# Inverse levels with a unit diagonal, gated attention inside them, and another order at the end of the mixer

## What was changed

The level masks now include the diagonal, and the identity is added once to the masked matrices, so a level's product is already the new X or XT. ScalarE copies it whole where VectorE added before. The product for XT goes to banks 3 and 4 from the second level on. Branch D's key transposes, scores, chunk contributions and output are issued after levels 1 to 4, the last Z unit in level 5, with D's head products, squares and copies on ScalarE. The branches reach the output projection in the order D, C, A, B (before: C, B, D, A), with other banks; the rows of `w_out` are stored in that order. Score products use half the rows (one head each), and the convolution's mean and variance come after branch A's output. `two(b)` and `four(b)` are a bank seen as 2x256 and 4x128. The diff is cut to its core.

```diff
-Y_CHUNK = (4, 2, 6, 0)
-
-PROJ = (0, 1, 5, 6)
+Y_CHUNK = (6, 4, 0, 2)
+
+PROJ = (3, 5, 0, 4)
...
-    put("lvl", np.stack(lv, 1).astype(np.float32))
+    put("lvl", np.stack([m | (r == q) for m in lv], 1).astype(np.float32))
...
+                def level(l):
+                    k, n = LEVELS * L + l, (LEVELS - 2) * L + l - 1
+                    for g in range(2):
+                        part = slice(4 * g, 4 * g + 4)
+                        if 0 < l < LEVELS - 1:
+                            e.wait_ge(sem("C_px"), 2 * n + g + 1)
+                            act(X[:, part, :], four(5 + g), ACT.Copy).then_inc(sem("C_xs"), 1)
+                        e.wait_ge(sem("C_p"), 2 * k + g + 1)
+                        act(XT[:, part, :], four((5 if l == 0 else 3) + g), ACT.Copy).then_inc(sem("C_x"), 1)
...
+                z_evac(L, 17)
+                hi(e, unit(L, 22))
                 e.wait_ge(sem("D_cum"), L + 1)
                 act(eb, cumd, ACT.Exp, scale=1.0 / 16).then_inc(sem("D_exp"), 1)
...
+                hi(e, unit(L, 23))
+                e.wait_ge(sem("D_qd"), L + 1)
+                for q in range(4):
+                    ins = act(qx[:, q, :], qd, ACT.Copy, scale=C("head32", q, q + 1))
+                ins.then_inc(sem("D_qx"), 1)
+                e.wait_ge(sem("D_ktr"), L + 1)
+                act(kltok, bank[2][:, 0:S].rearrange("p (t c) -> p t c", t=T), ACT.Copy).then_inc(sem("D_ktok"), 1)
+
+                level(2)
+                z_evac(L, 19)
+                square_A(0)
+                hi(e, unit(L, 24))
+
+                level(3)
+                z_evac(L, 20)
+                hi(e, unit(L, 25))
+
+                level(4)
                 z_evac(L, 21)
+                square_A(1)
+                tables(SET_SILU)
+                act(ogD, ogD, ACT.Silu).then_inc(sem("D_silu"), 1)
+                tables(SET_LN_EXP)
+                e.wait_ge(sem("D_o"), L + 1)
+                act(sqD, two(2), ACT.Square).then_inc(sem("D_sq"), 1)
+                act(oD, two(2), ACT.Copy).then_inc(sem("D_oc"), 1)
+                hi(e, unit(L, 26))
...
+                e.wait_ge(sem("C_xc"), L + 1)
+                act(yc2, yC, ACT.Square).then_inc(sem("C_sq2"), 1)
+                softmax(0)
+                e.wait_ge(sem("C_var"), L + 1)
+                act(yc2, two(2), ACT.Ln, bias=C("eps", 1, 2)).then_inc(sem("C_ln"), 1)
+                e.wait_ge(sem("C_ln"), L + 1)
+                act(yc2, yc2, ACT.Exp, scale=-0.5).then_inc(sem("C_rs"), 1)
+                softmax(1)
+                y_high(L, 1, "y_C")
+                for n, b in enumerate((1, 6, 7)):
...
-
-                for n, b in enumerate((2, 3, 4)):
-                    e.wait_ge(sem("A_tr"), 3 * L + n + 1)
-                    act(pt[:, 4 * n:4 * n + 4, :], bank[b][:, :].rearrange("p (a c) -> p a c", a=4), ACT.Copy)\
-                        .then_inc(sem("A_pt"), 1)
+                y_high(L, 2, "A_pv")
+
+                e.wait_ge(sem("B_var"), L + 1)
+                act(sqB, two(2), ACT.Ln, bias=C("eps", 2, 3)).then_inc(sem("B_ln"), 1)
+                e.wait_ge(sem("B_ln"), L + 1)
+                act(sqB, sqB, ACT.Exp, scale=-0.5).then_inc(sem("B_rs"), 1)
+                tables(SET_SILU)
+                e.wait_ge(sem("B_norm"), L + 1)
+                for i in range(PAIRS):
+                    ins = act(yT[:, 2 + i, :], acc[:, i, :], ACT.Silu, scale=V(L, "conv_g", i),
...
+                    if l == 0:
+                        zs_upto(L, 17, 18)
+                    if l == LEVELS - 1:
+                        zs_upto(L, 22, 24, (0,))
                     for g in range(2):
                         e.wait_ge(sem("C_m1s"), 2 * k + g + 1)
...
+                        if l > 0:
+                            e.wait_ge(sem("C_x"), 2 * (k - 1) + g + 1)
+                        for n in range(4 * g, 4 * g + 4):
+                            if 0 < l < LEVELS - 1:
+                                ins = mm(bank[5 + g][:, (n % 4) * P:(n % 4 + 1) * P], XT[:, n, :], mats[:, n, 2, :],
+                                         start=True, stop=True)
...
+                            o = bank[(5 if l == 0 else 3) + g][:, (n % 4) * P:(n % 4 + 1) * P]
...
+                    if 0 < l < LEVELS - 1:
                         zs_upto(L, 17 + l, 18 + l)
+                    if l == 1:
+                        e.wait_ge(sem("D_qd"), L + 1)
+                        for t in range(T):
+                            ins = e.transpose(bank[2][:, t * P:(t + 1) * P], kl[:, t * P:(t + 1) * P], ident)
+                        ins.then_inc(sem("D_ktr"), 1)
+                    elif l == 2:
+                        e.wait_ge(sem("D_qx"), L + 1)
+                        e.wait_ge(sem("D_ktok"), L + 1)
+                        for t in range(T):
+                            mm(bank[(2, 7)[t]][:, :], kd[:, t * P:(t + 1) * P], qx[:, :, t * P:(t + 1) * P],
+                               start=True, stop=True).then_inc(sem("D_att"), 1)
+                    elif l == 3:
+                        e.wait_ge(sem("D_atts"), T * (L + 1))
+                        for c in range(NCH - 1):
+                            rows = slice((c % 2) * HD, (c % 2 + 1) * HD)
+                            mm(con_D(c), kltok[rows, c // 2, :], vD[rows, c // 2, :], start=True, stop=True,
+                               skip_group_check=True).then_inc(sem("D_con"), 1)
+                    elif l == 4:
+                        e.wait_ge(sem("D_st"), (NCH - 1) * (L + 1))
+                        for i in range(PAIRS):
+                            o = bank[2][:, i * S:(i + 1) * S]
+                            for t in range(T):
+                                for m in range(2):
+                                    hh = 2 * i + m
+                                    mm(o[m * HD:(m + 1) * HD, t * P:(t + 1) * P], vD[:, t, hh * HD:(hh + 1) * HD],
+                                       attD(t)[:, hh, :], start=i == 0 and t == 0, stop=False, skip_group_check=True)
+                            for c in range(1, NCH):
+                                tok = slice(c * CHUNK, (c + 1) * CHUNK)
+                                ins = mm(o[:, tok], SD[:, c - 1, i * P:(i + 1) * P], qd[:, tok], start=False,
+                                         stop=c == NCH - 1, skip_group_check=True)
+                        ins.then_inc(sem("D_o"), 1)
+
+                for n in range(2):
+                    e.wait_ge(sem("A_sq"), 2 * L + n + 1)
+                    e.wait_ge(sem("z_out"), Z_UNITS * L + UA0 + 4)
+                    mm(bank[(1, 6)[n]][:, :], blk, sqA[n], start=True, stop=True).then_inc(sem("A_ms"), 1)
+                zs_upto(L, 22, 24, (1,))
...
+                scores(0)
+                e.wait_ge(sem("C_oc"), L + 1)
+                mm(bank[2][:, :], blk, yC, start=True, stop=True).then_inc(sem("C_mean"), 1)
+                scores(1)
+                e.wait_ge(sem("C_sq2"), L + 1)
+                mm(bank[2][:, :], blk, yc2, start=True, stop=True).then_inc(sem("C_var"), 1)
+                project(L, 0)
+                e.wait_ge(sem("A_p"), T * L + 1)
+                turn_p(0, 1)
+                e.wait_ge(sem("A_p"), T * (L + 1))
+                turn_p(1, 6)
+                turn_p(2, 7)
                 project(L, 1)
...
+                ins.then_inc(sem("A_pv"), 1)
+                e.wait_ge(sem("B_acc"), L + 1)
+                e.wait_ge(sem("C_ln"), L + 1)
+                mm(bank[2][:, :], blk, acc, start=True, stop=True).then_inc(sem("B_mean"), 1)
+                e.wait_ge(sem("B_xc"), L + 1)
+                mm(bank[2][:, :], blk, sqB, start=True, stop=True).then_inc(sem("B_var"), 1)
                 project(L, 2)
                 project(L, 3)
...
+                for g in range(2):
+                    e.wait_ge(sem("C_mats"), 8 * L + 4 * g + 4)
+                    tt(mats[:, 4 * g:4 * g + 4, 0, :], mats[:, 4 * g:4 * g + 4, 0, :], over4(ident), ALU.add)\
+                        .then_inc(sem("C_ai"), 1)
...
-                        tt(mats[:, 4 * g:4 * g + 4, 2, :], bank[3 + g][:, :].rearrange("p (a c) -> p a c", a=4),
+                        part = slice(4 * g, 4 * g + 4)
+                        tt(X[:, part, :] if l == 0 else mats[:, part, 2, :],
+                           bank[3 + g][:, :].rearrange("p (a c) -> p a c", a=4),
                            over4(C("lvl", l * P, (l + 1) * P)), ALU.mult).then_inc(sem("C_m1s"), 1)
...
-                        for q in range(4):
-                            ins = ts(qx[:, q, :], qd, C("head32", q, q + 1), None, ALU.mult)
-                        ins.then_inc(sem("D_qx"), 1)
-                    los(L, HELD + 13 + l, HELD + 14 + l)
...
+                    elif l == 3:
+                        for t in range(T):
+                            e.wait_ge(sem("D_att"), T * L + t + 1)
+                            tt(attD(t), four((2, 7)[t]), over4(C("mask_g", P, 2 * P)), ALU.mult)\
+                                .then_inc(sem("D_atts"), 1)
```

(154 more changed lines are left out.)

280 lines of the change are left out of this document (70 added, 210 removed).

## The computation

```python
for layer in range(DEPTH):
    xn = _rms_norm(h, mix_norm_g[layer])
    za, zb, zc, zd = _split(xn @ w_in[layer], SEGMENTS)
    ya = _mixer_dilated(za, ...)   # A: attention, RMS-normed q and k, softmax over a biased, masked score
    yb = _mixer_conv(zb, ...)      # B: 31-tap convolution, layer norm, SiLU
    yc = _mixer_rwkv7(zc, ...)     # C: delta rule; in chunks of 64 it needs inverses of unit triangular matrices
    yd = _mixer_gla(zd, ...)       # D: gated linear attention in chunks of 64, RMS norm, gate
    h = h + jnp.concatenate([ya, yb, yc, yd], axis=-1) @ w_out[layer]
    hn = _rms_norm(h, ffn_norm_g[layer])
    h = h + (_swiglu(hn, ...) if layer % 2 == 0 else _moe(hn, ...))   # 8 experts, the best 2 for each token
```

## Baseline

| what | value |
|---|---|
| median of 3 runs | 1461.94 us (1460.48 to 1465.41) |
| the profiled execution: its time, its span | 1463.79 us, 1461.9 us |
| TensorE busy | 1366.0 us, 93% |
| VectorE busy | 1128.0 us, 77% |
| ScalarE busy | 896.3 us, 61% |
| GpSimd busy | 178.6 us, 12% |
| mean granted TensorE clock | 0.971 |
| HBM read | 352.69 MB, 243 GB/s over the span |
| chain that ended last | TensorE 86%, VectorE 10%, ScalarE 2% of the span |

### One profiled run, no edit

The page is one execution under the profiler, slowest core; times in us unless marked ns, Lnnn a source line. Parts: engine busy times, 40 slices in busy tenths (PEclk is TensorE's granted clock), DMA queues, the critical chain, the costliest instruction groups (busy, mean ns, idle before and its releaser), DMA issues.

```text
span 1461.9 us, 22113 instructions
## 1 busy us (share of the span) xinstructions
PE 1366.0 (93%) x7094; PEld 1141.9 (78%) x7094; DVE 1128.0 (77%) x1363; ACT 896.3 (61%) x1214; POOL 178.6 (12%) x139
## 2 busy tenths in 40 slices
PE   7978879999989788889999999999999999999996
PEld 6878668888878785678878788788788787887884
DVE  5687656555466876569899898898998998988986
ACT  5521254444355212547877787778778777878774
POOL 0199300000001993000000000000000000000000
PEclk9999989999999999879999999999999999999998
DMA  9312225555442122249999999899999899998995
GB/s 322 113 58 71 69 107 179 185 182 188 143 142 89 58 75 71 101 138 349 347 333 347 353 336 340 330 372 332 338 356 347 328 357 351 329 350 318 375 334 204
DMA packets 97523, 355.25 MB, mean 243 GB/s; under 512 B 10960, under 2 KB 11360, under 8 KB 97344
## 3 DMA queue, kind: packets, MB, share of 16 engines
q1 hardware_dynamic: 97104, 352.99, 66.6%
q0 software_dynamic: 368, 1.57, 0.3%
HBM read 352.69 MB, written 1.84 MB: 243 GB/s over the span
## 4 chain that ended last, share of the span: by engine, by line
PE 86%; DVE 10%; ACT 2%; issue 1%; DMA 0%; SPq 0%; DVEq 0%; ACTq 0%
PE bank L771 72%; PE bank L1130 2%; DVE wlo L362 2%; PE bank L1080 2%; PE bank L907 1%; PE bank L900 1%; PE bank L1141 1%; PE bank L763 1%; DVE arena L1367 1%; DVE arena L1411 1%; PE bank L890 0%; PE bank L1200 0%; DVE arena L1392 0%; DVE xsq L1263 0%; ACT xsq L480 0%
## 5 line engine op out<-in xcount | busy, mean ns | idle before, releaser
L362 DVE TENSOR_TENSOR wlo<-raw,whi 128x1024 fp32r<-128x1024 f32 x464 | 568.6, 1247 | 85.5 <-ACT whi L357 80.6
L357 ACT ACTIVATE whi<-raw 128x1024 fp32r<-128x1024 f32 x464 | 488.3, 1059 | 171.2 <-DMA raw<-in_wst 83.7
L771 PE MATMUL bank<-whi,xhi 128*128 128x512 f32 (+1 forms) x1008 | 403.6, 400 | 3.2 <-DVE xlo L1292 1.7
L771 PE MATMUL bank<-whi,xlo 128*128 128x512 f32 (+1 forms) x1008 | 389.5, 386 | 0.0
L771 PE MATMUL bank<-wlo,xhi 128*128 128x512 f32 (+1 forms) x1008 | 387.5, 384 | 0.0
L362 DVE TENSOR_TENSOR wlo<-arena,whi 128x1024 fp32r<-128x1024 f32 x200 | 243.8, 1223 | 76.2 <-ACT whi L357 73.8
L357 ACT ACTIVATE whi<-arena 128x1024 fp32r<-128x1024 f32 x200 | 210.5, 1057 | 66.8 <-PE bank L771 59.3
L771 PEld LDWEIGHTS bank<-whi,xhi 128*128 128x128 f32 x1008 | 190.5, 189 | 41.0 <-issue 2.9
L771 PEld LDWEIGHTS bank<-whi,xlo 128*128 128x128 f32 x1008 | 190.2, 189 | 39.5
L771 PEld LDWEIGHTS bank<-wlo,xhi 128*128 128x128 f32 x1008 | 191.1, 190 | 36.1 <-issue 1.9
L771 PE MATMUL bank<-whi,hthi 128*128 128x512 f32 x440 | 174.8, 397 | 8.9 <-DVE htlo L1552 8.9
(11 more groups left out here) (269 smaller groups left out, 1325.1 us busy)
## 6 DMA issues: line engine op xcount, KB each, us to landing
raw<-in_wst SPq DMA_DIRECT2D x464, 512.0 KB, 5.2
arena<-in_wst SPq DMA_DIRECT2D x200, 512.0 KB, 5.0
con<-in_cons SPq DMA_DIRECT2D x1, 1414.0 KB, 10.8
h<-in_x SPq DMA_DIRECT2D x1, 1024.0 KB, 4.9
out_h<-h SPq DMA_DIRECT2D x1, 1024.0 KB, 5.2
lor<-in_lora SPq DMA_DIRECT2D x1, 768.0 KB, 12.0
ext_dram<-arena POOLq DMA_DIRECT2D x1, 768.0 KB, 6.8
bias<-ext_dram POOLq DMA_DIRECT2D x1, 512.0 KB, 5.6
```

Of the source, the lines that this page charges most:

```text
L357: e.activation(whi[:, n % HELD, :], landing(n), ACT.Copy).then_inc(sem("w_high"), 1)
L362: e.tensor_tensor(wlo[:, n % HELD, :], landing(n), whi[:, n % HELD, :].bitcast(F32), ALU.subtract).then_inc(sem("w_split"), 1)
L771: ins = mm(out_, a, b, start=start and n == 0, stop=stop_ and n == 2, skip_group_check=True)
```

## Expected

TensorE, busiest in the mixers but alternating with VectorE, was taken as the bound; 7 us from the levels plus 7 from the tail less about 3 of new waits gave 11 per layer, 22 in two: 1440 us, range 1428 to 1454.

## On the chip

New time over old: 0.9714, so faster.

The changed kernel takes 1419.85 us in the median of six runs, the kernel before 1461.99 us; the ratio is 0.9714, with a 95% interval of 0.9691 to 0.9737. It is 42 us faster. The forecast was 1440 us with a range of 1428 to 1454 us: the direction was right, the gain was nearly twice the one forecast and outside the range. The profiled execution took 1426.52 us, 6.7 us above the median, so the traces explain 37.2 us of span; for the rest there is no trace.

The account below looks back on a forecast made before the run.

Parts of the forecast that it names:

- a new wait of over 2 us in each level: Levels: ScalarE's in-order copies behind a weight copy delay twelve levels, eating the gain; 1468 us, chance of slower 0.07.
- New waits: Gated attention's normalisation in the state chain, last copies, convolution's mean and variance: about 3 us cost per layer, an estimate.
- the levels' term: Levels: of TensorE's 9.2 us wait per layer for VectorE's mask product, 7 us expected back.
- The tail's term: Tail, 568 to 592 us: the 4.7 us wait for oD's square and most low-clock cost go, together 7 us.
- A second term: Outside the two mixers: the rest of the program should only start earlier; no gain counted.

## Afterwards

### Why it gained 42 us, and why 22 were forecast

**The main cause.** TensorE's time in a mixer was lost in two places, in the six levels of the matrix inverse and in the tail behind branch C's result, and the change uses one to pay for the other. In the levels VectorE was the bound: with its additions alone replaced by ScalarE's copies the levels of the first mixer take 44.4 us instead of 56.7. That room alone brought nothing (1464.38 us, ratio 1.0007), because work behind the levels also waited for GpSimd, whose convolution ended near 159 us whether the levels ended early or late. The change fills the room with gated attention, the last projection unit and branch A's mean squares. The levels of the first mixer stay as long as they were (56.7 and 56.9 us), and the tail falls from 57.2 to 32.4 us. An estimate shows the trade: with the low clock's share taken off (one less the granted clock, which is the share of full speed that TensorE was given, times the stage), TensorE's work in the tail falls by 13.9 us (48.4 less 5.1, then 29.4), and the levels take up 13.8 us (45.7 less 5.1, then 54.4) with 8.5 us of idle time and 5.1 us of lost clock that they had. In the tail another 5.8 us of idle time and 5.1 us of lost clock are gone.

The same is seen against a kernel with the relieved levels and the freed tail but that work still in the tail (1453.09 us): the levels are 13.6 us longer (43.3 to 56.9) and the tail is 26.5 us shorter (58.9 to 32.4). TensorE's busy time in the levels rises by 12.8 us, so there it fills room almost one for one. In the tail it stood with waits and a low clock: busy falls by 18.5 us, of which the clock (0.91 of 58.9 us to 1.00) is an estimated 5.3 us, and idle from 11.0 to 3.0 us. This kernel has another order of the branches and score products on all rows, so not all of the 26.5 us is the moved work.

Each half was undone alone. With VectorE making the copies again, the head products still on ScalarE, the kernel takes 1443.81 us (0.9879 against 0.9714, 24 us lost); with gated attention behind the levels it takes 1440.15 us (0.9840, 18 to 20 us lost). In both the tail stays at 32.4 us and the levels' stage grows from 56.9 to 65.4 and 65.3 us.

**Point by point.** The forecast expected 7 us back of the 9.2 us that TensorE waits for VectorE in the levels. The wait is 2.5 us in both mixers, and the levels' idle time falls by 8.5 and 8.3 us, so this held for the idle time. That VectorE set that wait held too: without the additions alone the levels take 44.4 us. What its head products were worth by themselves was not measured.

The forecast feared that ScalarE, serving in order, would make a new wait of over 2 us in each level. That did not happen: no wait of TensorE in the levels is put down to ScalarE.

New waits were to cost about 3 us per layer. They came to 5.4 us: 1.7 us at the convolution's variance, which was named, and 3.7 us ahead of the levels, where the two additions of the identity delay a weight split. That stage went from 16.6 to 20.6 us in the first mixer and from 15.7 to 20.6 us in the second; this price was not named.

**The step that failed** is the levels' term: it counted 7 us per layer for the wait and nothing for the low clock behind that wait. The levels gave 13.6 us of idle time and lost clock in the first mixer (8.5 and 5.1) and 9.8 us in the second (8.3, and 1.6 from 0.94 of 55.2 us to 0.97 of 58.5 us), 11.7 in the mean. The clock was in sight, 0.79 in a stretch of the levels that the forecast itself read, and entered no term. The tail's term, 7 us for one wait and the low clock of one 24 us stretch, was near in the mean but not in each mixer: without the work that moved, idle time and lost clock fell by 10.9 us in the first and 5.2 us in the second.

A second term was put at nothing: the rest of the program was only to start earlier. Over the four stages of both mixers the two layers gave 31.6 us, where 22 were forecast; the levels' 4.7 us too few, twice, are nearly all of the difference, as the other misses nearly cancel. Another 5.6 us of the traces lie outside these stages, where the mean clock differs as well. For the last 4.9 of the 42.1 us between the medians there is no trace. By the stages alone the time would have been 1430 us, inside the range; what took it out of the range is in these last two parts, and their cause stays open. Over the whole profiled executions TensorE's idle time fell by 22.9 us (95.9 to 73.0) and its lost clock by an estimated 16.8 us (0.971 of 1461.9 us, 0.982 of 1424.7 us); the forecast's sum has 17.4 and 5.2 us of them.

Of TensorE's clock the traces show this. In the first mixer of the kernel before TensorE stands idle for 4.5 us, up to 96.4 us. The granted clock is 0.68 from 94 to 96 us and 0.50, 1.2 of 2.4 GHz, from 96 to 100 us; with TensorE busy from 96.4 us on, it is 1.00 again from 102 us. The Trainium skill, "TensorE: Matmul & The Clock Gate", What's actually happening, says that the gate's setting follows how busy the array has recently been; the trace agrees with it there. What the clock is worth by itself is only partly settled. With the waits filled by idle products the levels became 4.0 us shorter in the first mixer at 1.00 instead of 0.91, yet the whole kernel won only 3.7 us (0.9975) at a mean clock of 0.986, as high as the changed kernel's (0.980 to 0.985). A wait of 2.0 us for GpSimd's squares stands in its tail, so the convolution was at least a part of what bound it next. Idle products with the convolution freed were not tried.

**The bound that the forecast did not see** is GpSimd. It is busy 12% of the span, but 53.5 of 56.7 us in the levels, and in the kernel before TensorE's program had the key and query squares and branch B's mean from it ahead of most of the tail. The trace before shows no wait for it, since branch C's result came only 4 us before the convolution ended. Freeing the tail from it alone gave 1468.64 us (1.0026); with the levels relieved as well it gave 1453.09 us (0.9907), 11.3 us below the 1464.38 us (1.0007) of the relieved levels alone. The changed kernel needs the convolution only ahead of the third chunk of the output projection.

**What stays open.** The last projection unit, the score products on half the rows and the order of the branches were not undone one by one. A new order alone does not explain the tail: in the order C, D, A, B with gated attention still in it, the tail took 57.1 and 58.9 us. The order of the changed kernel, D, C, A, B, was not tried without the moved work. Four executions of the changed kernel lie near 1419.5 us, with a mean clock of 0.985, and two near 1426 us, with 0.980 and 0.982; the trace is of one of the two.

### What to carry to other kernels

Where two engines take turns, relief of one and work to fill its partner's waits belong together. Here relief of the levels alone was worth nothing (1.0007), because a third engine stood behind it, and 11 to 14 us (0.9907) with that engine out of the way; the moved work and the new tail, with the copies still on VectorE, were worth 18 to 21 us (0.9879); all together it was 42 us. Work that moves from a stretch with waits and a low clock into one with room takes its own time off the first and adds to the second only what the room cannot hold, so put the work, the waits and the low clock into the sum of both stretches. And look for the engine with a long program in order that ends just behind the bound: it shows no wait until something else gets faster.

### What the runs showed of the hardware

The same weight split on VectorE (128x1024, two inputs in SBUF) takes 2056 ns in the median between 76 and 142 us, where GpSimd convolves, and 1220 ns from 162 to 211 us, where it does not. The two answers, of the kernel before (shortest, median and longest in ns):

```profile
L362 DVE TENSOR_TENSOR wlo<-raw,whi x9: 1214/2056/2315, 76.6 to 141.9; 128x1024 fp32r<-128x1024 f32 x9
```

```profile
L362 DVE TENSOR_TENSOR wlo<-raw,whi x7: 1218/1220/1226, 177.5 to 206.8; 128x1024 fp32r<-128x1024 f32 x7
```

The Trainium skill, "SBUF — State Buffer", SBUF: two separate sides, says that a VectorE instruction with two SBUF inputs and a GpSimd instruction that reads SBUF exclude each other on a shared pair of ports for a whole instruction, while ScalarE never waits there. The trace agrees: beside the convolution the weight split takes 2056 ns for 1220, and ScalarE's copy of the same 128x1024 weights takes 1058 ns in the median beside it and 1046 ns without it. The two additions of the identity (128x512, both inputs in SBUF), which the change put beside the convolution, took 1370 ns each in the first mixer, where a product of that shape behind the convolution takes 696 ns. The head products went from 1082 ns in the mean on VectorE (514 to 1423 in the first mixer) to 497 ns on ScalarE beside the same convolution. So for them ScalarE was a good place for a second reason than being idle. The additions of the levels read one input from a PSUM bank and took 681 ns beside the convolution, the additions into h of that shape 684 ns without it: for them this reason does not hold.
